# Eight products of the output projection moved to the head of each fox and rwkv step

## The chip, the cores and the metric

The kernel runs on one core of one Trainium2 chip. The metric is the device time of one execution in microseconds; the time of a kernel is the median of its runs. A core has the engines PE (matrix products into PSUM), DVE (vector), ACT (scalar functions), POOL (general) and SP, which here issues the DMA transfers. Each runs its own instructions in order, and they wait for each other on semaphores.

## The reference, cut to what matters

Two blocks of a model run one after the other over 2048 tokens of width 1024. The first is a hybrid layer with five mixers; the second has a sparse attention and a gated recurrence.

```python
def hybrid_layer(x, mem, ...):
    h = rms_norm(x, norm_g)
    proj = h @ w_in
    pa, pb, pc, pd, pm = split_cols(proj, GROUP_COLS)
    ya = spatial_gating(a_u, a_v, sgu_norm_g, sgu_w, sgu_b)
    yb = forgetting_attention(b_q, b_k, b_v, b_f + fox_f_b, fox_q_g, fox_k_g)
    yc = mlstm(...)
    yd = rwkv7_time_mix(...)
    ym = memory_attention(...)
    mixed = jnp.concatenate([y * jax.nn.silu(z) for y, z in branches], axis=-1)
    return x + mixed @ w_out
```

The change touches only the order in which `x + mixed @ w_out` is worked off (`mixed` is 2048 x 1280, `w_out` 1280 x 1024), while attention `yb` ("fox") and recurrence `yd` ("rwkv") are computed.

## The kernel before, in words

The work is staged: input projection, mLSTM and memory attention, then `fox_rwkv_and_gating`, then the second block. The middle stage has 18 **steps**, k = 0 to 17, each a block of instructions for all engines that ends with all engines meeting (L134) and the next step's head releasing them together. Step k does the fox attention of token tile k (128 tokens) against all tiles up to k, in pieces of 512 keys: one piece for k < 4, two for k = 4 to 7, three for k = 8 to 11, four from k = 12; the rwkv front half of tile k; the rwkv back half (the state's update and the outputs) of tile k - 1; gating of tile k + 1; and, for k from 2 to 15, the **output product** of tile k - 2 (`out_product`).

The output product of a tile takes two halves n of 512 columns, each with ten slices of 128 rows j. Numbers are split into a high and a low part, so each (n, j) has three products of 128x128 by 128x512 into one PSUM bank: high x high weight (L1417), low x high weight (L1418), high x low weight (L1420). The weights lie split in HBM; a slice (n, j, a) is 256 KB, a = 0 the high and a = 1 the low part. SBUF has `OUT_SLOTS` = 5 slots (`fox_ow`). L1398 loads the next slice into a slot that the semaphore `o_used` says is free. From k = 3 (`ahead` true, 13 steps) the first five slices, (0,0,0) to (0,2,0), were already loaded and awaited at the end of the step before. DVE adds the bank to x (L1428 of the kernel before), SP stores x of the tile before at the head (L1377) and loads the x of this tile (L1384) once that store has landed.

The order inside a step is written by hand as **places**: each part yields a number between 0 and 1 before a group of instructions, and `together` merges the parts on each engine by that number. Places set the order alone; nothing waits for a place. The other names used below: L1671 is the product of queries and keys of one attention piece, taken by DVE in L1642; L2684 and L2686 are short products of the rwkv back half; L2465, L2468, L2471 are the token shift of the rwkv front half on DVE, whose result ACT (L2427) passes to L2563 and L2564 on PE; L2567 and L2568 lead over DVE and ACT (L2485, L2436) to the decay, L2571, and L2696 is the first product of the recurrence that needs all of this. L2556 are the small products of the solve. L1336 turns the mixers' outputs for the next output product (bank and `fox_mS`, three loads `fox_om` of 128 KB each). L301 to L303 are products of the second projection, a later stage in which 512-wide products stand one behind another.

The head times of the steps k = 3 to 15 are 1449.4, 1515.3, 1590.1, 1662.1, 1735.6, 1810.5, 1892.0, 1973.7, 2056.4, 2142.1, 2230.9, 2316.5 and 2404.2 us; below a step is named by its head's time.

## Time and profile before

| | us |
|---|---|
| median of 3 runs | 5005.95 |
| lowest, highest | 4989.76, 5011.58 |
| the profiled execution, its own time | 5015.02 |
| its span | 5013.4 |
| PE busy | 4250.0 (85%) |
| PE weight load busy | 3149.5 (63%) |
| DVE busy | 2656.4 (53%) |
| ACT busy | 1937.1 (39%) |
| POOL busy | 732.9 (15%) |
| mean granted clock of PE, share of full | 0.857 |

Times in the profile count from the span's start. [...] An idle time stands in square brackets behind an instruction, with what ended it. PE's busy time includes time in which a product is only finishing.

### The profile page before, as it was taken

To read this page: it belongs to the slowest core of one execution; us is meant where nothing else is said; L and a number is where in the kernel's file an instruction comes from. 1 tells how busy PE (TensorE), PEld (TensorE's weight loads), DVE (VectorE), ACT (ScalarE), POOL (GpSimd) and SP (SyncE) were. 2 spreads that over 40 slices of the span, in tenths; PEclk is the share of its full clock that TensorE was granted. 3 is DMA by queue.
4 is the path that set the end of the run, shared out by engine and by line. 5 is a ranking of instruction groups with operands and counts; after the bars stand their busy time and mean duration, and the time that the engine had idled before them with its cause. 6 is when DMAs were issued, how large, how long until landed. Compare 5 with 4: busy or idle time off the path is not lost. (4 is left out here: it accounts for less than half of the span.)

```text
span 5013.4 us, 66174 instructions
## 1 busy us (share of the span) xinstructions
PE 4250.0 (85%) x23522; PEld 3149.5 (63%) x23522; DVE 2656.4 (53%) x5590; ACT 1937.1 (39%) x4022; POOL 732.9 (15%) x755
## 2 busy tenths in 40 slices
PE   7997899985788899989879999977788887877589
PEld 5885777775566666666658888833344444555467
DVE  3113444444566655555411111068889888888546
ACT  3112232323333333333311101034677767767621
POOL 3111111100100000000000000022223333434500
PEclk9998999986588888989889999966578887787789
DMA  5326656664465555454352211210000001010033
GB/s 187 123 108 218 221 201 226 199 214 148 143 215 198 194 172 177 158 173 154 113 183 90 82 66 69 59 60 19 19 20 20 20 20 38 20 39 18 32 136 116
DMA packets 293737, 585.32 MB, mean 117 GB/s; under 512 B 47944, under 2 KB 80364, under 8 KB 293244
## 3 DMA queue, kind: packets, MB, share of 16 engines
q1 hardware_dynamic: 293408, 581.10, 34.1%
q8 instruction: 187, 3.06, 0.3%
q14 instruction: 142, 1.16, 0.1%
HBM read 453.03 MB, written 127.94 MB: 116 GB/s over the span
## 5 line engine op out<-in xcount | busy, mean ns | idle before, releaser
L3051 PE MATMUL ds_big<-ds_ikT,ds_iqT 64*128 64x512 f32 (+3 forms) x608 | 385.2, 767 | 76.3 <-ACT ds_iqT L3028 56.4
L3518 POOL TENSOR_TENSOR ds_E<-ds_bT 128x256 f32<-128x256 f32 x112 | 72.1, 643 | 2410.9 <-ACT ds_bT L3487 2232.1
L301 PE MATMUL g_acc<-g_ws_hi,g_hT_hi 128*128 128x512 f32 (+1 forms) x1024 | 386.9, 378 | 0.0
L302 PE MATMUL g_acc<-g_ws_lo,g_hT_hi 128*128 128x512 f32 (+1 forms) x1024 | 385.3, 376 | 0.0
L303 PE MATMUL g_acc<-g_ws_hi,g_hT_lo 128*128 128x512 f32 (+1 forms) x1024 | 385.2, 376 | 0.0
L529 PE MATMUL mm_big<-mm_gw_hi,mm_ghT_hi 128*128 128x512 f32 (+1 forms) x768 | 322.0, 419 | 30.9 <-PEq L134 30.9
L3107 DVE TENSOR_SCALAR_CACHE_REDUCE ds_seen<-ds_eq,ds_num 128x2048 uint16<-128x2048 uint16 (+13 forms) x224 | 331.3, 1479 | 26.3 <-issue 4.3
L531 PE MATMUL mm_big<-mm_gw_hi,mm_ghT_lo 128*128 128x512 f32 (+1 forms) x768 | 303.2, 395 | 0.0
L530 PE MATMUL mm_big<-mm_gw_lo,mm_ghT_hi 128*128 128x512 f32 (+1 forms) x768 | 302.7, 394 | 0.0
L3147 ACT ACTIVATE ds_signs<-ds_lo,ds_at 128x2048 bf16<-128x2048 uint16 (+13 forms) x224 | 291.3, 1301 | 2.1 <-issue 0.7
L328 DVE COPY g_stage<-g_acc 128x512 f32<-128x512 f32 (+1 forms) x64 | 41.5, 649 | 459.2 <-PE g_acc L303 459.2
L3014 DVE SCALAR_TENSOR_TENSOR ds_score<-ds_rel,ds_iw,ds_score 128x512 f32<-128x512 f32 (+3 forms) x266 | 216.4, 817 | 67.5 <-ACT ds_rel L3035 50.5
L3051 PEld LDWEIGHTS ds_big<-ds_ikT,ds_iqT 64*128 64x128 f32 x608 | 108.4, 235 | 213.8 <-issue 81.2
L347 ACT ACTIVATE g_stage<-g_acc 128x512 f32<-128x512 f32 (+1 forms) x64 | 36.2, 566 | 502.4 <-PE g_acc L303 502.4
L3035 ACT ACTIVATE ds_rel<-ds_big 128x512 f32<-128x512 f32 (+3 forms) x304 | 162.8, 539 | 171.1 <-PE ds_big L3051 94.4
L3626 PEld LDWEIGHTS ds_big<-ds_E 128*128 128x128 f32 x896 | 135.9, 231 | 133.8 <-POOL ds_E L3525 65.9
L303 PEld LDWEIGHTS g_acc<-g_ws_hi,g_hT_lo 128*128 128x128 f32 x1024 | 193.7, 189 | 35.4
L301 PEld LDWEIGHTS g_acc<-g_ws_hi,g_hT_hi 128*128 128x128 f32 x1024 | 193.9, 189 | 35.0
L302 PEld LDWEIGHTS g_acc<-g_ws_lo,g_hT_hi 128*128 128x128 f32 x1024 | 193.9, 189 | 34.8
L3399 PE MATMUL ds_big<-ds_pT,ds_ct 128*128 128x128 f32 x1088 | 168.4, 299 | 50.5 <-ACT ds_pT L3309 50.1
L1627 ACT ACTIVATE fox_pT<-fox_big 128x512 f32<-128x512 f32 (+3 forms) x160 | 85.4, 534 | 325.1 <-PE fox_big L1695 324.9
L1031 PE MATMUL fp_acc<-fp_ws_hi,fp_hT_hi 128*128 128x512 f32 (+1 forms) x528 | 198.1, 375 | 10.4 <-issue 5.3
(550 smaller groups left out, 10117.7 us busy)
## 6 DMA issues: line engine op xcount, KB each, us to landing
fox_ow<-halves SPq DMA_DIRECT2D x600, 256.0 KB, 3.2
mm_ghT_hi<-turned SPq DMA_DIRECT2D x96, 512.0 KB, 4.0
mm_ghT_lo<-turned SPq DMA_DIRECT2D x96, 512.0 KB, 5.1
proj<-g_stage SPq DMA_DIRECT2D x112, 256.0 KB, 2.0
proj<-mm_gstage SPq DMA_DIRECT2D x80, 256.0 KB, 5.0
mm_x<-proj SPq DMA_DIRECT2D x64, 256.0 KB, 3.7
second_raw<-in_w_in SPq DMA_DIRECT2D x56, 256.0 KB, 4.0
proj<-fp_stage SPq DMA_DIRECT2D x48, 256.0 KB, 2.0
```

The lines of the kernel that those rows point to most:

```text
L301: pe.matmul(sums, hT.hi[:, k, tile], wt.hi[:, k, 0:width], start=(k == 0), stop=False)
L302: pe.matmul(sums, hT.hi[:, k, tile], wt.lo[:, k, 0:width], start=False, stop=False)
L303: mm = pe.matmul(sums, hT.lo[:, k, tile], wt.hi[:, k, 0:width], start=False, stop=(k == KD - 1))
L529: pe.matmul(sums, b.hT.hi[:, u % 3, k], wt.hi[:, k, 0:width], start=(k == 0), stop=False)
L530: pe.matmul(sums, b.hT.hi[:, u % 3, k], wt.lo[:, k, 0:width], start=False, stop=False)
L531: m = pe.matmul(sums, b.hT.lo[:, u % 3, k], wt.hi[:, k, 0:width], start=False, stop=(k == KD - 1))
L1031: pe.matmul(sums, hT.hi[:, j % 3, n], ws.hi[:, n, at], start=(n == 0), stop=False)
L3014: d = dve.scalar_tensor_tensor(out=score[:, x:x + wd], in0=rel[:, n % 2, 0:wd], scalar=sg, in1=score[:, x:x + wd], op0=ALU.mult, op1=ALU.add)
L3051: pe.matmul(big[:, n % 2, 0:wd], iqT[o, h // 2], b.ikT[o, x:x + wd], start=True, stop=True)\
L3107: dve.tensor_scalar(seen, hi, cand, 0.0, ALU.is_ge, ALU.add, accum_out=count)
L3147: act.activation(signs, lo, ACT.Sign, bias=now, accum_out=sums[:, bit:bit + 1])
L3399: m = pe.matmul(big[:, 5, h * P:(h + 1) * P], b.ct[:, x // P + t], pT[:, (h * NP + p) % 2, t], start=(p == 0 and t == 0), stop=(x + (t + 1 ...
```

## The change

`out_product` gets another table of places for its n = 0 half when `ahead` is true: j = 0, 1 and the first slice of j = 2 get places 0 to 0.0004, the second slice of j = 2 gets 0.025, and j = 3 to 9 are spread evenly from 0.05. The third product of every (n, j) now has a place of its own, 0.4 of the pitch behind the first two. SP's reload of a slot is placed 0.004 behind the product that frees it.

```diff
--- before.py
+++ after.py
@@ -1365,8 +1365,15 @@
     arrived = (s.ow_in0, s.ow_in1, s.ow_in2, s.ow_in3, s.ow_in4)
     slices = [(n, j, a) for n in range(2) for j in range(OUT_K) for a in range(2)]
     halves = x[:].rearrange("p (n c) -> p n c", n=2)
-    at = lambda n, j: 0.005 + 0.4 * n + 0.37 * j / OUT_K
     cols = lambda n: slice(n * 512, (n + 1) * 512)
+
+    def at(n, j, a=0):
+
+        if n == 0 and j < 3 and ahead:
+            return 0.0002 * j if (j, a) != (2, 1) else 0.025
+        if n == 0 and ahead:
+            return 0.05 + 0.325 * (j - 3 + 0.4 * a) / (OUT_K - 3)
+        return 0.005 + 0.4 * n + 0.37 * (j + 0.4 * a) / OUT_K
 
     def sync(sp):
         yield 0.0
@@ -1377,7 +1384,7 @@
             sp.dma_start(b.x_out[(t - 1) * P:t * P, :], x[:]).then_inc(s.ox_stored, 16)
         for q in range(OUT_SLOTS, len(slices)):
             n, j, a = slices[q - OUT_SLOTS]
-            yield at(n, j + 0.5 * a + 0.5)
+            yield at(n, j, a) + 0.004
             if q == 2 * OUT_SLOTS:
                 if t:
                     sp.wait_ge(s.ox_stored, 16)
@@ -1416,6 +1423,7 @@
                 whi, wlo = wr[:, q % OUT_SLOTS], wr[:, (q + 1) % OUT_SLOTS]
                 pe.matmul(bank, mS.hi[:, j], whi, start=(j == 0), stop=False)
                 pe.matmul(bank, mS.lo[:, j], whi, start=False, stop=False).then_inc(s.o_used, 1)
+                yield at(n, j, 1)
                 landed(pe, q + 1)
                 pe.matmul(bank, mS.hi[:, j], wlo, start=False, stop=(j == OUT_K - 1)).then_inc(s.o_used, 1)
```

Line numbers of the change are higher than those before by 7 in `out_product` (L1417, L1418, L1398, L1384 become L1424, L1425, L1405, L1391), by 8 from its third product on (L1420 becomes L1428, L1671 becomes L1679, L2571 becomes L2579).

PE, the head of step k = 8, before:

```order
L1417 MATMUL fox_big<-fox_ow,fox_mS_hi 128x512
L1418 MATMUL fox_big<-fox_ow,fox_mS_lo 128x512
L1420 MATMUL fox_big<-fox_ow,fox_mS_hi 128x512
L1671 MATMUL fox_big<-second_raw,fox_q 128x512
L2684 MATMUL fox_big<-fox_S,fox_XT 128x128
L2686 MATMUL fox_big<-fox_x,fox_G 128x64 x2
L2684 MATMUL fox_big<-fox_S,fox_XT 128x128
L2686 MATMUL fox_big<-fox_x,fox_G 128x64 x2
L1417 MATMUL fox_big<-fox_ow,fox_mS_hi 128x512
L1418 MATMUL fox_big<-fox_ow,fox_mS_lo 128x512
L1420 MATMUL fox_big<-fox_ow,fox_mS_hi 128x512
L1671 MATMUL fox_big<-second_raw,fox_q 128x512
```

and of the change:

```order
L1424 MATMUL fox_big<-fox_ow,fox_mS_hi 128x512
L1425 MATMUL fox_big<-fox_ow,fox_mS_lo 128x512
L1428 MATMUL fox_big<-fox_ow,fox_mS_hi 128x512
L1424 MATMUL fox_big<-fox_ow,fox_mS_hi 128x512
L1425 MATMUL fox_big<-fox_ow,fox_mS_lo 128x512
L1428 MATMUL fox_big<-fox_ow,fox_mS_hi 128x512
L1424 MATMUL fox_big<-fox_ow,fox_mS_hi 128x512
L1425 MATMUL fox_big<-fox_ow,fox_mS_lo 128x512
L1679 MATMUL fox_big<-second_raw,fox_q 128x512
L2692 MATMUL fox_big<-fox_S,fox_XT 128x128
L2694 MATMUL fox_big<-fox_x,fox_G 128x64 x2
L2692 MATMUL fox_big<-fox_S,fox_XT 128x128
```

Eight products stand ahead of the attention piece and of the short products instead of three. The ninth, L1428, and the three of the next slice follow behind the short ones.

PE, the same step up to the decay's product (L2571 before, L2579 of the change; L2571 and L2572 of the change are L2563 and L2564 before), before:

```order
L2563 MATMUL fox_big<-consts_sb,fox_x 16x128
L2564 MATMUL fox_big<-consts_sb,fox_x 16x128
L1417 MATMUL fox_big<-fox_ow,fox_mS_hi 128x512
L1418 MATMUL fox_big<-fox_ow,fox_mS_lo 128x512
L1420 MATMUL fox_big<-fox_ow,fox_mS_hi 128x512
L2567 MATMUL fox_big<-fox_lo,fox_loT 128x256
L2568 MATMUL fox_big<-fox_lo,fox_loT 128x256
L1671 MATMUL fox_big<-second_raw,fox_q 128x128
L1417 MATMUL fox_big<-fox_ow,fox_mS_hi 128x512
L1418 MATMUL fox_big<-fox_ow,fox_mS_lo 128x512
L1420 MATMUL fox_big<-fox_ow,fox_mS_hi 128x512
L1417 MATMUL fox_big<-fox_ow,fox_mS_hi 128x512
```

and of the change:

```order
L1679 MATMUL fox_big<-second_raw,fox_q 128x512
L2571 MATMUL fox_big<-consts_sb,fox_x 16x128
L2572 MATMUL fox_big<-consts_sb,fox_x 16x128
L1424 MATMUL fox_big<-fox_ow,fox_mS_hi 128x512
L1425 MATMUL fox_big<-fox_ow,fox_mS_lo 128x512
L2575 MATMUL fox_big<-fox_lo,fox_loT 128x256
L2576 MATMUL fox_big<-fox_lo,fox_loT 128x256
L1679 MATMUL fox_big<-second_raw,fox_q 128x128
L1428 MATMUL fox_big<-fox_ow,fox_mS_hi 128x512
L1424 MATMUL fox_big<-fox_ow,fox_mS_hi 128x512
L1425 MATMUL fox_big<-fox_ow,fox_mS_lo 128x512
L1428 MATMUL fox_big<-fox_ow,fox_mS_hi 128x512
```

Between the two rwkv pairs stand two products instead of three, the third one behind them, and then three more; up to the decay's product 18 have been issued in place of 15.

SP, the head of the same step, before:

```order
L1377 DMA x<-fox_ox 128x1024
L1598 DMA fox_z<-proj 128x256
L1398 DMA fox_ow<-halves 128x512
L1305 DMA fox_om<-mixed 128x256
L1306 DMA fox_om<-mixed 128x256
L1307 DMA fox_om<-mixed 128x256
L1398 DMA fox_ow<-halves 128x512 x4
L1384 DMA fox_ox<-in_x 128x1024
```

and of the change:

```order
L1384 DMA x<-fox_ox 128x1024
L1405 DMA fox_ow<-halves 128x512 x5
L1606 DMA fox_z<-proj 128x256
L1391 DMA fox_ox<-in_x 128x1024
L1405 DMA fox_ow<-halves 128x512
L1305 DMA fox_om<-mixed 128x256
L1306 DMA fox_om<-mixed 128x256
L1307 DMA fox_om<-mixed 128x256
```

The first five reloads come straight behind the store of x, and z, the load of x and the three loads for the turn come after them.

## Rows read from the trace of the kernel before

**Rows 1.** Timeline, PE and DVE, head of the step of 1735.6.

```profile
1735.63 0.77 PE L1417 MATMUL fox_big<-fox_ow,fox_mS_hi 128*128 128x512 f32 x1 [2.18 <-PEq L134]
...
1736.62 0.63 PE L1420 MATMUL fox_big<-fox_ow,fox_mS_hi 128*128 128x512 f32 x1
...
1737.04 1.91 PE L1671 MATMUL fox_big<-second_raw,fox_q 65*128 65x512 f32 x2
...
1738.68 1.26 DVE L2471 TENSOR_TENSOR fox_x<-fox_x,fox_pv 128x1056 f32<-128x1056 f32 x1
...
1740.07 0.69 DVE L1642 CUSTOM_DVE_ANT_0 fox_L<-fox_big,consts_sb 128x512 f32<-128x512 f32 x1
```

**Rows 2.** Stretches: start:end, us, busy PE, PEld, DVE, ACT, POOL, clock, DMA, GB/s.

```profile
1515.30:1543.30 28.00, 26.59 (x93) 20.47 (x94) 15.65 (x40) 12.91 (x31) 0.00 (x0) 0.59 0.68 233
1590.10:1618.10 28.00, 26.02 (x125) 18.91 (x125) 15.92 (x40) 13.02 (x31) 0.00 (x0) 0.83 0.73 246
1735.60:1763.60 28.00, 25.75 (x128) 18.43 (x128) 16.36 (x40) 13.43 (x31) 0.00 (x0) 0.87 0.74 246
1810.50:1838.50 28.00, 27.93 (x114) 20.30 (x114) 17.14 (x44) 13.78 (x31) 0.00 (x0) 0.68 0.70 238
1892.00:1920.00 28.00, 27.90 (x108) 20.06 (x109) 17.33 (x44) 13.89 (x31) 0.00 (x0) 0.67 0.70 234
2142.10:2170.10 28.00, 26.82 (x88) 18.41 (x89) 17.29 (x44) 12.76 (x27) 0.00 (x0) 0.63 0.65 223
2230.90:2258.90 28.00, 27.05 (x123) 19.14 (x124) 18.54 (x48) 14.55 (x32) 0.00 (x0) 0.81 0.72 246
2316.50:2344.50 28.00, 26.36 (x129) 19.01 (x130) 18.81 (x48) 14.68 (x32) 0.00 (x0) 0.88 0.72 245
2404.20:2432.20 28.00, 27.44 (x115) 18.41 (x116) 15.26 (x38) 11.26 (x23) 0.00 (x0) 0.80 0.55 182
```

**Rows 3.** Timeline, PE: first L2696 of six steps.

```profile
1542.98 0.38 PE L2696 MATMUL fox_big<-fox_S,fox_XT 128*128 128x128 f32 x1
...
1613.93 0.38 PE L2696 MATMUL fox_big<-fox_S,fox_XT 128*128 128x128 f32 x1
...
1759.57 0.49 PE L2696 MATMUL fox_big<-fox_S,fox_XT 128*128 128x128 f32 x2
...
1836.84 0.39 PE L2696 MATMUL fox_big<-fox_S,fox_XT 128*128 128x128 f32 x2
...
2173.85 0.39 PE L2696 MATMUL fox_big<-fox_S,fox_XT 128*128 128x128 f32 x2
...
2257.97 0.27 PE L2696 MATMUL fox_big<-fox_S,fox_XT 128*128 128x128 f32 x1
```

**Rows 4.** Stretches of a head, a hollow and the second projection, columns as rows 2.

```profile
1810.50:1818.00 7.50, 7.43 (x21) 5.72 (x22) 6.85 (x13) 4.33 (x7) 0.00 (x0) 0.50 0.65 210
2152.60:2159.50 6.90, 5.75 (x28) 3.88 (x26) 5.23 (x17) 2.72 (x6) 0.00 (x0) 0.99 0.82 279
2571.80:2575.80 4.00, 4.00 (x12) 3.13 (x11) 1.81 (x4) 0.73 (x2) 0.00 (x0) 0.50 0.44 135
2575.80:2580.00 4.20, 4.20 (x23) 3.54 (x22) 0.00 (x0) 0.04 (x1) 0.00 (x0) 0.98 0.02 4
2605.30:2610.00 4.70, 4.70 (x13) 3.73 (x12) 0.69 (x1) 1.08 (x2) 0.00 (x0) 0.50 0.42 126
```

**Rows 5.** Timeline: L2571 on PE in two steps, first L1642 of another.

```profile
1748.27 0.70 PE L2571 MATMUL fox_big<-fox_wa,consts_sb 128*128 128x256 f32 x2
...
1826.23 1.05 PE L2571 MATMUL fox_big<-fox_wa,consts_sb 128*128 128x256 f32 x2
...
2234.27 0.69 DVE L1642 CUSTOM_DVE_ANT_0 fox_L<-fox_big,consts_sb 128x512 f32<-128x512 f32 x1 [0.38 <-PE fox_big L1671]
```

**Rows 6.** Waits of PE from 1449 to 2480 us: total, times, longest.

```profile
PE fox_big L1420 <- DMA fox_ow<-halves: 5.6, 8, 1.3
...
PE fox_big L1417 <- DMA fox_ow<-halves: 4.4, 7, 1.4
```

## The prediction

> **What bounds the kernel now.** I read the granted clock first, then the timelines of the step heads, then the waits. A step begins where all engines are released together; its first product waits 2.18 us for that [rows 1]. The first 28 us of each of the 13 steps of the change are in the stretches by engine [rows 2]: PE is busy 25.8 to 27.9 us of 28 while its granted clock is only 0.59 to 0.88, and DVE is busy for 15 to 19 us. So TensorE is full, and it is full because it is slow. [...] The table has nine rows; four of its values stand for two steps each (0.83, 0.87, 0.68, 0.67), 13 in all. The sum of 1 - c is 0.41 + 2x0.17 + 2x0.13 + 2x0.32 + 2x0.33 + 0.37 + 0.19 + 0.12 + 0.20 = 3.19, so **179 us at the low clock**. Every step starts low. It is low for 7.3 us in the best steps with two pieces of attention, and for some 18 us in the four steps with three pieces. The two worst rows (0.59, 0.63) are steps that rose, fell again and stayed low: 23.0 against 9.5 us in the next step, and 20.7 against 10.6 us, together 23.6 us in second stretches. That leaves 155 us in the first stretches.
>
> **What low clock costs.** The row at which I measure is L2696, the first products of the recurrence after its chain through ACT and DVE [rows 3]. From the head to it the step of 1515.3 takes 27.7 us, the next one (1590.1) 23.8: 3.9 us for 13.5 us more of low clock, 0.29 per us. The steps of 2142.1 and 2230.9: 31.8 against 27.1, 4.7 us for 10.1, or 0.46. From the last two-piece step (1735.6: 24.0) to the first with three (1810.5: 26.3): 2.4 us for 17.9 - 7.3 = 10.6 us, or 0.22, and that still holds the third piece's own work. It is under a half because DVE soon is next: it is busy 6.85 of the first 7.5 us of a step [rows 4].
>
> **Part 1: eight products at the head.** PE's order shows eight products in a row, then the attention piece L1671. Today it is three, then L1671. At the low clock a product starts every 0.43 us (L1420 at 1736.62, L1671 at 1737.04 [rows 1]), so the block is 3.4 us, and with L1671 (1.91 us) 5.3 us without a gap. Today the head is a mixture: three, L1671, twelve short products, three, and the clock stays low though in the step of 1810.5 PE counts as busy 27.93 of 28 us [rows 2]. What a gapless run does, the second projection shows: its 512-wide products ran at the low clock for 4.0 us in one place, at 0.98 right behind, and for 4.7 us in another [rows 4]. I take 4.4 us for every step, 13 x 4.4 = 57 us in place of 155: **98 us less at the low clock**. Bounds of the price: 0.22 and 0.46. I take 0.25, near the lower, since 4 x 13.6 = 54 of the 98 us lie in the three-piece steps, whose own row is 0.22. Gain: 98 x 0.25 = **24 us** (bounds 22 and 45).
>
> The eighth product needs the fifth slice, and all five were awaited in the step before, so nothing new is waited for. The products are moved, not added. L1671 and the short products of the rwkv back half get five more ahead of them (2.1 us low), L2563 six more; up to L2571 there are now 18 where 15 stood. Those three, 0.7 us at the full clock (half of 0.43 each), come off PE's work later in the step, but what hangs on L2571 waits for them where PE sets it: in the four three-piece steps, **3 us** lost.
>
> **Part 2: what the block delays.** L1671 ends 3.3 us after the head today (1738.95) and DVE takes it at 4.5, right behind L2471 [rows 1]. With 2.1 us more ahead it ends at 5.5 at the low clock, or near 4.9 if the clock rises at 4.4. DVE, in order, then stands 0.4 to 1.0 us; with 0.4 us in nine steps I lose **4 us**. In the four steps with four pieces DVE takes L1671 before L2471 (2234.27, a wait of 0.38 us [rows 5]). There it is 1.4 us later, but what follows it, L2563 on PE, was late on PE's own account and comes sooner; I count nothing, bound 4 x 1.4 = 6 us.
>
> **Part 3: the slices' loads.** SP now issues the loads into the first freed slots directly behind the store of x, ahead of z and of the 384 KB for the turn, and the load of x comes before the tenth slice. Its new wait, for the store of x, stands in front of all this; the store was issued 0.14 us after the head and lands in about 3 us, and SP gets there only after the eighth product, at 3.4 us: nothing. Ahead of the slice that product ten needs (about 6 us after the head) lie 0.5 + 0.5 MB; at the 210 GB/s of the first 7.5 us [rows 4] that is 4.9 us, issued from 0.2 us on: in time, barely. Today PE loses 5.6 + 4.4 us to late slices [rows 6]. Wider pitch (0.046 of a step for 0.037) gives each slot more time. Gain **2 us**, bounds +6 (half a us in each step) and -8.
>
> **Part 4: third product 0.4 of a pitch later.** It lets L1671, L2556 or a transpose go one product (0.2 us) sooner, and itself falls into the wait behind. The work is the same: zero, bounds -3 and +3.
>
> **Sum:** -24 + 3 + 4 - 2 = **-19 us**. The profiled execution took 5015.0 us (span 5013.4, the rest outside it), 9 us above the median of 5006.0; from the median I get **4987 us**. The three runs lie 22 us apart, about 0.4%, so 0.5% (25 us) is what I call told apart from no change.
>
> **The rivals.**
>
> *More is gained.* The clock rises, stays up, and the price is nearer 0.46, as in the four-piece steps: 98 x 0.4 = 39 us, and the 23.6 us of second stretches vanish at 0.4: 9 more. 5006 - 48 = 4958. For it: the steps that fell again are the dearest rows. Against: DVE's share.
>
> *The clock falls again.* After the block there is less dense work left, while ACT and DVE work through the decay: between 2152.6 and 2159.5 PE, just raised to the full clock, was busy 5.75 of 6.9 us [rows 4], and half of that step's 20.7 low us came after that. A PE that is fast from 4.4 us on reaches that hollow sooner and with a wider pitch. Such a fall costs 3.9 to 4.7 us [rows 3]. If five steps more than today fall, 5 x 4.3 = 22 us and the gain is gone: 5006. What decides is whether PE has work in the 7 us before L2571. [...]
>
> *DVE hides it.* If the chain through DVE and ACT sets L2571 in every step, an early clock buys nothing. L2571 comes 12.7 us after the head in the step of 1735.6 and 15.7 in that of 1810.5 [rows 5]; 3 us lie open in four steps at least, which speaks against. It would give 4 to 8 us: 5000.
>
> *Slower: the block is only in the way.* If the clock doesn't rise sooner (the rise depends on something else than a gapless run), five more products of 0.43 us stand ahead of everything in each step: 13 x 2.1 = 28 us, 5034. It decides if the low stretch still lasts beyond about 7 us in most steps. Against it: both rises in the second projection.
>
> [...]
>
> **How the numbers follow.** My forecast (a gain of 8 to 33 us) 0.48; more gained 0.17; falling again 0.17; hidden by DVE 0.11; slower 0.07. Faster by over 0.5% means below 4981: some 0.19 of the forecast and all of the second case, 0.36. Slower by over 0.5%, above 5031: half of the last case and a little of the third, 0.05. Within: 0.59. The range goes from the second case's 4960 to 5012, which takes in the re-fall and DVE cases; outside are the slower case and the extremes.
>
> **What would show it.** In the stretches of 28 us from each head the granted clock should be about 0.92 (4.4 us low), above all in the three-piece steps (0.68 now), whose L2696 should come 2 to 4 us sooner than now, and L2571 near 13 us after the head. DVE's first L1642 should start 0.4 to 1.0 us later. Waits of the products for their slices should be below the 10 us of now, and none of them in the first 6 us. The forecast is wrong if the clock in those 28 us doesn't rise to 0.85 on average (from 0.755), if it rises and L2696 doesn't move, or if steps grow later than at L2696.

## The result, and the profile after

The changed kernel takes **5027.05 us** (median of 20 runs, 5012.19 to 5045.57), the kernel before 5005.97 us (median of 20 runs on the same chip, 4989.56 to 5027.65). The ratio is 1.0042, with a 95% interval of 1.0027 to 1.0056: slower by 21 us. The forecast was 4987 us with a range from 4960 to 5012; the measured time lies outside it, on the other side of no change. Of all runs in this document one was a slow one (7080.81 us at a granted clock of 0.705, a run of e6_before_outside below, whose others have 0.855 or more), and it is left out.

| | before | after |
|---|---|---|
| median | 5005.97 | 5027.05 |
| the profiled execution, its own time | 5015.02 | 5014.98 |
| span of the profile | 5013.4 | 5013.4 |
| mean granted clock of the profile | 0.857 | 0.860 |

The two profiled executions happen to be equally long: that of before is 9 us above its median, that of after 12 us below. So the totals of the two profiles are not compared here, only their steps. Twelve of the 13 steps can be measured from head to head (from 1439.9 to 2421.6 us after, from 1449.3 to 2404.1 before; times "behind the head" count from a step's first product, up to 0.15 us later). They take 981.6 us after and 954.8 before, 26.8 us more; a step ahead of them that the block doesn't touch (one head at 1308.7 us before and 1305.7 after) was 6.9 us shorter in the profile after, and behind the twelve 17.5 us are regained in stages that the change leaves alone.

In steps, the two-piece ones (k = 4 to 7) got 13.0 us longer together (2.4, 3.3, 3.1, 4.2), the three-piece ones (k = 8 to 11) 13.2 us shorter (2.0, 3.3, 4.7, 3.2), the four-piece ones (k = 12 to 14) 21.8 us longer (3.9, 9.8, 8.1), and the step k = 3 got 5.0 us longer. The change works in some steps and harms in others.

First the clock, as [rows 2] shows it for the kernel before. It is given as a share of PE's full speed, and the clock records of both traces hold two shares only, 1.00 and 0.50 (94 stretches of each before, 100 of each after). So a mean of c over 28 us means 56(1 - c) us at 0.50, the low clock. The stretches of 28 us behind the heads of the steps, columns as there, after:

```profile
1511.00:1539.00 28.00, 24.15 (x91) 18.04 (x93) 15.66 (x40) 12.81 (x31) 0.00 (x0) 0.70 0.72 245
1588.20:1616.20 28.00, 26.22 (x104) 19.51 (x104) 15.84 (x40) 13.05 (x31) 0.00 (x0) 0.68 0.75 251
1740.20:1768.20 28.00, 26.03 (x88) 18.50 (x88) 16.37 (x40) 12.86 (x30) 0.00 (x0) 0.65 0.72 245
1819.30:1847.30 28.00, 26.52 (x119) 19.43 (x120) 16.88 (x44) 13.55 (x31) 0.00 (x0) 0.78 0.74 253
1898.80:1926.80 28.00, 26.50 (x147) 19.66 (x149) 17.68 (x48) 14.19 (x33) 0.00 (x0) 0.92 0.77 265
1977.20:2005.20 28.00, 26.39 (x145) 19.41 (x146) 17.45 (x45) 14.25 (x32) 0.00 (x0) 0.92 0.77 264
2137.70:2165.70 28.00, 25.33 (x83) 17.52 (x85) 17.20 (x44) 12.32 (x27) 0.00 (x0) 0.68 0.64 226
2230.40:2258.40 28.00, 25.50 (x85) 17.66 (x87) 17.33 (x44) 12.68 (x27) 0.00 (x0) 0.68 0.67 227
2421.70:2449.70 28.00, 27.46 (x147) 19.76 (x149) 16.27 (x42) 11.52 (x24) 0.00 (x0) 0.94 0.60 198
```

Two things are to be seen. The three rows at 0.92 to 0.94 are what was forecast for all. And the other rows are at 0.65 to 0.78, most of the two-piece steps lower than before (0.65 at 1740.2 for 0.87 at 1735.6; only the first row is higher, 0.70 for 0.59). Over all 13 stretches the mean is 0.754 as before, which by 56(1 - c) is 179 us at the low clock in both. The low clock went away at one place and came back at another. Where, the step of 1740.2 shows in three pieces:

```profile
1740.20:1745.80 5.60, 5.55 (x12) 3.77 (x13) 4.22 (x6) 4.33 (x7) 0.00 (x0) 0.50 0.77 255
1745.80:1752.60 6.80, 6.14 (x29) 3.87 (x28) 6.34 (x17) 0.37 (x1) 0.00 (x0) 0.98 0.91 289
1752.60:1766.20 13.60, 12.35 (x35) 9.23 (x36) 5.12 (x17) 7.04 (x18) 0.00 (x0) 0.51 0.64 226
```

The clock rises 5.8 us after the head, where it was 7.5 before. Then it **falls again** after 6.8 us at full speed and stays low for 13.6 us. Read in this way, the clock rises 2.8 to 5.8 us after the head in all 13 steps (6.9 to 18.6 us before), and in 10 of them it is low again 10.7 to 15.4 us behind the head (two before, at 12.7 and 17.5 us). The three that stay up are those of 1898.8, 1977.2 and 2421.7. In the three four-piece steps that fall the second low stretch is the longest, 20.5 us, from about 14 to 34.5 us after the head.

What PE does from the head up to the fall, from its timeline:

```profile
1740.25 0.77 PE L1424 MATMUL fox_big<-fox_ow,fox_mS_hi 128*128 128x512 f32 x1 [2.18 <-PEq L134]
...
1743.80 1.91 PE L1679 MATMUL fox_big<-second_raw,fox_q 65*128 65x512 f32 x2
...
1751.38 0.51 PE L1424 MATMUL fox_big<-fox_ow,fox_mS_hi 128*128 128x512 f32 x1 [0.18 <-DMA fox_ow<-halves]
...
1753.85 0.79 PE L1428 MATMUL fox_big<-fox_ow,fox_mS_hi 128*128 128x512 f32 x1 [1.74 <-DMA fox_ow<-halves]
1754.44 1.06 PE L2579 MATMUL fox_big<-fox_wa,consts_sb 128*128 128x256 f32 x2
```

The block goes as planned: eight products, from the second on 0.43 us from start to start, and L1679 directly behind. (Each counts as busy for 0.63 us, the first for 0.77, past the start of the next, as L1420 does in [rows 1].) Between it and the decay's products (L2579, the L2571 of before) PE has many short products and ten more of the output product, and ahead of the last of these, a third product, it stands for 1.74 us, waiting for the slice. The clock falls 0.7 us into this wait. The waits of PE over the 13 steps (total, times, longest), where [rows 6] had 5.6 and 4.4:

```profile
PE fox_big L1428 <- DMA fox_ow<-halves: 12.6, 12, 1.7
...
PE fox_big L1424 <- DMA fox_ow<-halves: 8.0, 13, 1.2
```

So 20.6 us of waiting for slices instead of 10.0, and nearly all of it stands in the **hollow**, the stretch between 8 and 15 us after the head. In the four-piece steps there is another wait in it, for DVE, of 1.1 to 1.5 us just ahead of the decay's product, and the clock falls during this one in the three of them that fall:

```profile
PE fox_big L2579 <- DVEq L2499: 4.9, 5, 1.5
```

Before had such waits too (0.95 to 1.6 us), so they are not new. What the clock costs shows at the first products of the recurrence, L2704 (the L2696 of [rows 3]):

```profile
1539.28 0.49 PE L2704 MATMUL fox_big<-fox_S,fox_XT 128*128 128x128 f32 x2
...
1768.91 0.49 PE L2704 MATMUL fox_big<-fox_S,fox_XT 128*128 128x128 f32 x2
...
1921.26 0.38 PE L2704 MATMUL fox_big<-fox_S,fox_XT 128*128 128x128 f32 x2
...
2173.39 0.39 PE L2704 MATMUL fox_big<-fox_S,fox_XT 128*128 128x128 f32 x2
...
2265.91 0.38 PE L2704 MATMUL fox_big<-fox_S,fox_XT 128*128 128x128 f32 x2
```

From the first product of their steps (1740.25 above) the second, fourth and fifth are 28.7, 35.6 and 35.4 us; before, the same steps had 23.9, 31.7 and 27.1. The first row's step (k = 4) has 28.2 for 27.6, in both with a fall. In the step of 1898.8, whose clock stayed up, it is 22.4 us, where before it was 26.9.

The sums in 28 us are equal, and yet the steps are longer, because 28 us don't show all of it. Over the twelve whole steps the low clock from the head to the first rise went from 143 to 52 us, and all the low clock behind the first rise from 81 to 203 us. The two have different prices. A straight-line fit over the twelve steps in each of the twelve traces of the experiments below, 144 steps without the two kernels compared here (one constant for each k, one for the block, two for added products ahead of and behind the decay), gives 0.30 us of step per us of the first kind and 0.42 of the second, with standard errors of 0.02 and 0.01, and for the block itself 0.25 us a step with an error of 0.21, which can't be told from nothing. By these prices, an estimate from one trace of each kernel, the change gains 27 us at the heads, loses 51 behind the rises and 3 by the block, 27 us longer in all; measured are 26.8.

### The profile page after: what moved, and what is told of

It reads as the page before. It is cut to its first block and busy times, and to the rows that moved or that the text cites. A ratio compares the mean times of both kernels' runs of the same rounds, so it can differ in the third digit from the quotient of the medians.

```text
span 5013.4 us, 66174 instructions
## 1 busy us (share of the span) xinstructions
PE 4246.5 (85%) x23522; PEld 3146.7 (63%) x23522; DVE 2653.0 (53%) x5590; ACT 1935.7 (39%) x4022; POOL 736.4 (15%) x755
## 5 line engine op out<-in xcount | busy, mean ns | idle before, releaser
L303 PEld LDWEIGHTS g_acc<-g_ws_hi,g_hT_lo 128*128 128x128 f32 x1024 | 193.5, 189 | 35.4
L3634 PE MATMUL ds_big<-ds_E 128*128 128x128 f32 x896 | 156.5, 329 | 60.6 <-POOL ds_E L3533 42.1
```

The lines of the kernel that those rows point to most:

```text
L303: mm = pe.matmul(sums, hT.lo[:, k, tile], wt.hi[:, k, 0:width], start=False, stop=(k == KD - 1))
L3634: m = pe.matmul(big[:, 6 + l % 2, h * P:(h + 1) * P], E[:, l % 2, h], E[:, l % 2, h], start=True, stop=True)
```

## The experiments

The leading theory: the **block** (the eight products at the head) raises the clock early, but the products that were moved to the head are missing in the stretch ahead of the decay's products, and there the clock falls again, and stays low for longer than it had gained at the head. The rivals: the third product's own place and SP's new order cost; the late slices make the hollow; the block is only in the way. All twelve kernels ran beside the kernel before, in three groups (e1 to e4, e5 to e8, e9 to e12; its median was 5004.81, 5008.03 and 5010.66 us in them). The change itself was not run again in these groups, so a difference to it is one between groups, whose own medians of before lie up to 5 us apart. "Low" is 56(1 - c), summed over the 13 stretches of 28 us from each step's first product; some stretches printed below begin up to 0.5 us earlier or later, which moves their sum by up to 6 us. "Falls" are steps whose clock rose and was low again within 18 us of the head. "Slices" is PE's waiting for slices in `out_product`.

| kernel | median | ratio to before, 95% | low, us | falls | slices, us |
|---|---|---|---|---|---|
| before | 5005.97 | | 179 | 2 | 10.0 |
| the change | 5027.05 | 1.0027 to 1.0056 | 179 | 10 | 20.6 |
| e1_no_block | 4999.84 | 0.9974 to 1.0016 | 217 | 1 | 11.9 |
| e2_thirds_together | 5021.59 | 1.0022 to 1.0059 | 196 | 10 | 18.4 |
| e3_three_piece_only | 4992.84 | 0.9963 to 0.9999 | 164 | 4 | 16.0 |
| e4_loads_later | 5019.91 | 1.0020 to 1.0057 | 196 | 9 | 18.8 |
| e5_repeats_in_hollow | 4975.22 | 0.9916 to 0.9960 | 56 | 0 | 10.6 |
| e6_before_outside | 4999.05 | 0.9963 to 1.0003 | 157 | 4 | 15.0 |
| e7_five_at_head | 5010.87 | 0.9990 to 1.0028 | 163 | 10 | 36.7 |
| e8_denser | 5002.45 | 0.9966 to 1.0003 | 118 | 12 | 28.6 |
| e9_zero_products | 4971.95 | 0.9893 to 0.9951 | 56 | 0 | 8.3 |
| e10_repeats_behind | 5044.36 | 1.0058 to 1.0110 | 205 | 12 | 19.3 |
| e11_repeats_no_block | 5002.74 | 0.9959 to 0.9998 | 126 | 0 | 9.5 |
| e12_one_repeat | 4990.86 | 0.9956 to 0.9988 | 115 | 5 | 15.0 |

The last three columns are from one profiled execution each, which can lie 20 us from the median. Which steps fall differs somewhat from one execution to the next, so a difference of two or three falls says little.

### The parts of the change alone

e1_no_block takes the four lines of the block out of `at`:

```diff
     def at(n, j, a=0):
-        if n == 0 and j < 3 and ahead:
-            return 0.0002 * j if (j, a) != (2, 1) else 0.025
-        if n == 0 and ahead:
-            return 0.05 + 0.325 * (j - 3 + 0.4 * a) / (OUT_K - 3)
         return 0.005 + 0.4 * n + 0.37 * (j + 0.4 * a) / OUT_K
```

> The changed kernel without the block at the head: all products are at the even places of before, but the third one of each three still stands 0.4 of a pitch behind the first two, and SP still goes by the new order. If the block causes the loss (theory: the clock that rises early falls again in the hollow before the decay's product), this is the kernel before within 8 us (about 5006), with two or three of the 13 steps that fall again and 170 to 190 us of low clock in the first 30 us of the steps. If the third product's place or SP's order costs (rival), it is as slow as the changed kernel, about 5027, with the late slices of that kernel (some 20 us of waits).

It is the kernel before within the interval. The new place of the third product and SP's new order cost nothing that can be told; the loss is the block's. Its profile misses one number that was expected: 217 us at the low clock in place of 170 to 190. That execution took 5021.7 us, 22 above its median, and several of its steps simply rose late.

e2_thirds_together keeps the block and sends each later third product directly behind its first two:

```diff
-                yield at(n, j, 1)
+                if n == 0 and j == 2 and ahead:
+                    yield at(n, j, 1)
                 landed(pe, q + 1)
```

> The changed kernel with its block, but from there on each third product right behind its first two again, in the order of SP unchanged. If the block causes the loss, the time stays near 5027 (5017 to 5037), the clock still falls again 10 to 16 us after the head in 8 or more of the 13 steps. If the third product's waits just before the decay's product make the fall (rival), those waits go and the falls with them: fewer than 5 falls and 5006 or less.

Ten falls, 5021.6 us: the third product's place doesn't make them.

e4_loads_later takes two kinds of transfers out of the hollow, the load of x and the loads for the next step's recurrence:

```diff
-            if q == 2 * OUT_SLOTS:
+            if q == (17 if ahead else 2 * OUT_SLOTS):
...
-            yield 0.15
+            yield 0.45
             n = rwkv_loads(B, sp, s.r_ahead, proj, i + 1, s.shifted)
```

> The changed kernel, with the transfers that are not needed early taken out of the stretch before the decay's product: the two loads for the next step's recurrence (1 MB) at 0.45 of a step instead of 0.15, the load of x (0.5 MB) seven slices later. If the late slices, with the DMA engines 91 per cent busy, make the hollow in which the clock falls, the waits for slices in these steps go from 20.6 us to under 10, at most 4 of 13 steps fall again and the time is about 5000. If the hollow is in the places of the products themselves (rival), the waits go down but 8 or more steps fall and the time stays within 8 us of 5027.

Neither side is quite right. The waits for slices did not go below 10 us, they stayed at 18.8, and so did the falls:

```profile
PE fox_big L1428 <- DMA fox_ow<-halves: 17.5, 12, 3.5
...
PE fox_big L1424 <- DMA fox_ow<-halves: 1.3, 4, 0.5
```

The large loads were not what the slices waited for. What was not moved is the order on SP in front of the awaited slice. SP's issues in the step of 1740.2 of the change:

```profile
1747.88 0.43 SPq L1305 DMA_DIRECT2D fox_om<-mixed  x1
...
1749.31 3.16 SPq L1405 DMA_DIRECT2D fox_ow<-halves  x5
```

The slice that PE waits for until 1753.85 is the first of these five. The last product that reads its buffer starts at 1747.56 and ends at 1747.96. SP issues the three loads for the turn first (L1305 to L1307), and the slice 1.4 us after that end. It lands 4.5 us after its issue. No run moved these three loads, so how much of the waits is SP's order and how much the few buffers stays open. That the waits make the falls is left undecided by this run too, since it didn't take them away.

### Where the block gains

e3_three_piece_only has the block only in the steps k = 8 to 11:

```diff
+    blocked = 6 <= t < 10
+
     def at(n, j, a=0):
-        if n == 0 and j < 3 and ahead:
+        if n == 0 and j < 3 and blocked:
             return 0.0002 * j if (j, a) != (2, 1) else 0.025
-        if n == 0 and ahead:
+        if n == 0 and blocked:
             return 0.05 + 0.325 * (j - 3 + 0.4 * a) / (OUT_K - 3)
```

> The block only in the four steps with three pieces of attention (k = 8 to 11), everywhere else the even places. In the changed kernel these four were 2.0, 3.3, 4.7 and 3.2 us shorter than before, all the others longer. If an early clock is worth its price where it stays up (theory), this gives 13 us less than the first run of this call, about 4993 if that one is at 5006, and those four steps stay 78 to 82 us long. If the four steps only looked short because of what the steps ahead of them left (rival), the time is that of the first run.

4992.8 us, 12 less than before in its group and 7 less than e1, where 13 were expected; the intervals of e1 and e3 overlap. The four steps took 82.5, 78.5, 79.1 and 81.3 us. e6_before_outside is the same with all other steps word for word as before the change (the two lines `yield at(n, j, a) + 0.004` and `yield at(n, j, 1)` only where `blocked`):

> The block and the even places of the change only in the four steps with three pieces; in all other steps the products and SP's loads exactly as before the change. The three-piece-only run before this was at 4993, with its nine other steps in the even form whose late third products cost the four-piece steps 6 us in the profile. If that is so, this gives 4988 (4980 to 4996), faster than both. If the form outside does not matter (rival), 4993, the same as that run; above 5000 if that gain was chance.

It was expected at 4988 and came to 4999, 9 less than before in its group, with an interval that takes in no change. So the better form outside bought nothing that can be told. Where the clock in a step is shows why this design is a gamble. The same step, k = 9, in e3 and then in e6:

```profile
1884.60:1912.60 28.00, 26.78 (x151) 19.45 (x149) 17.21 (x48) 14.11 (x33) 0.00 (x0) 0.93 0.78 264
```

```profile
1883.00:1911.00 28.00, 26.90 (x100) 19.15 (x101) 16.71 (x43) 13.39 (x31) 0.00 (x0) 0.68 0.74 246
```

The program of this step is the same in both; only steps ahead of it differ. In e3 one of the four blocked steps fell, in e6 three did (82.9, 81.5, 82.6 and 81.8 us). The block with nothing added in the hollow keeps the clock in some steps and loses it in others, and the intervals of the two runs overlap: what it is worth in these four steps alone stays open between nothing and 13 us.

e7_five_at_head makes the block smaller, slices 0 to 2 (five products), the rest evenly behind:

```diff
-        if n == 0 and j < 3 and ahead:
-            return 0.0002 * j if (j, a) != (2, 1) else 0.025
+        if n == 0 and j < 2 and ahead:
+            return 0.0002 * j if (j, a) != (1, 1) else 0.025
         if n == 0 and ahead:
-            return 0.05 + 0.325 * (j - 3 + 0.4 * a) / (OUT_K - 3)
+            return 0.05 + 0.325 * (j - 2 + 0.4 * a) / (OUT_K - 2)
```

> The changed kernel with five products at the head instead of eight (three slices), the other eight slices of the first half at even places. If the loss comes from the products that are missing before the decay, it is smaller with three products fewer moved: 5 to 8 of 13 steps fall again and the time lies near 5012 (5004 to 5020). If a block of any size that raises the clock early brings the fall (rival), 10 or more fall and it stays near 5022 to 5027. If five are too few to raise the clock, it rises as before at 7 us or later and the time is near 5006.

The time, 5010.9, is the theory's (5012), the count of falls, ten, the rival's. They are the ten of the other kernels in number only: five of them last 3.4 us or less of low clock, where the change's last 6.8 to 20.5. The count was the wrong thing to forecast; the sum at the low clock, 163 us for the change's 179, goes with the time.

### The hollow itself

e5_repeats_in_hollow changes nothing of the order. It sends the third product of slices 3 to 5 four times, which needs no load:

```diff
                 landed(pe, q + 1)
+                if n == 0 and 3 <= j < 6 and ahead:
+                    for _ in range(3):
+                        pe.matmul(bank, mS.hi[:, j], wlo, start=False, stop=False)
                 pe.matmul(bank, mS.hi[:, j], wlo, start=False, stop=(j == OUT_K - 1)).then_inc(s.o_used, 1)
```

> The changed kernel with nine products more in the stretch between the block and the decay's products: in each of the 13 steps the third product of slices 3, 4 and 5 is sent four times instead of once (no load more; the three terms of the low part are counted four times in the sum, so the output differs a little from the reference). At the full clock this is 9 x 0.22 x 13 = 26 us of products more. If the clock falls because TensorE has too little to do there, the falls in the first 16 us of the steps go from 10 of 13 to 4 or fewer, and with some 4 us saved by each the time is about 5025 or less in spite of the added work. If the falls come from something else (rival), 8 or more stay and the added work is paid in full, much of it at the low clock: 5055 or more.

**4975.2 us**: 117 products more, and the kernel is 52 us faster than the change and 33 faster than before. Not one of the 13 steps falls. The step that corresponds to 1740.2 above:

```profile
1728.00:1756.00 28.00, 27.21 (x148) 20.38 (x150) 16.81 (x44) 13.84 (x32) 0.00 (x0) 0.93 0.78 264
```

The direction was expected (5025 or less), a gain over the kernel before was not.

e10_repeats_behind is the control: the same nine repeats with `6 <= j < 9`, behind the decay's products.

> The same nine repeats as in the run at 4975, but of slices 6, 7 and 8, behind the decay's products instead of ahead of them (the output differs a little from the reference by the low parts counted four times). If the place is what counts, the clock falls in 8 or more of 13 steps at 10 to 16 us as in the changed kernel and the time is 5035 to 5055, the added products on top. If more dense work anywhere in the step does it (rival), the time is below 4990.

5044 us (six runs), 17 more than the change. Twelve falls. The step's 28 us, and in it the stretch at the full clock before the fall:

```profile
1739.80:1767.80 28.00, 26.66 (x93) 19.21 (x94) 16.34 (x40) 12.70 (x30) 0.00 (x0) 0.68 0.72 244
1744.10:1750.80 6.70, 6.10 (x30) 4.00 (x29) 5.59 (x15) 1.51 (x5) 0.00 (x0) 1.00 0.97 308
```

So it is not more work that helps, but work at this place. The same nine products are worth -52 us ahead of the decay and cost +17 us behind it.

e11_repeats_no_block asks whether the block is needed at all. It is the kernel before with repeats of the third product of slices 2 to 4 (`2 <= j < 5`), which there stand ahead of the decay.

> The kernel before, without the block, with nine repeats in each of the 13 steps, of the third product of slices 2, 3 and 4 (the three slices ahead of the decay's products there; the output differs a little from the reference by the low parts counted four times). If the block is needed for the early rise and the repeats only hold the clock, the steps with three pieces still rise late (at 10 us or more) and the time is 4995 to 5020. If the repeats alone give the gain and the block nothing (rival), 4975 or less.

5002.7 us, 8 less than before in its group. No step falls, but they rise late; a three-piece step:

```profile
1880.70:1908.70 28.00, 26.55 (x114) 19.21 (x114) 17.36 (x44) 13.76 (x31) 0.00 (x0) 0.79 0.70 230
```

It is at 0.79, where 0.67 stood before; its clock rises 11.7 us after the head, 18.3 before, so the repeats also bring the rise forward somewhat. The two-piece steps rise at 3.7 to 9.8.

e12_one_repeat is e5 with `range(1)`.

> The run at 4975 with one repeat of each of the three third products instead of three: 3 products more in a step, not 9. If every bit of work in the hollow counts in proportion, 5 to 8 of 13 steps fall and the time is near 5000 (4990 to 5010). If the hollow needs only a little more, at most 3 fall and the time is 4970 or less, since 17 us of products less are added. If the nine repeats worked by something else than filling, 8 or more fall and it stays at 5020 to 5030.

4990.9 us and five falls. Three products more in a step are enough for eight steps, not for all.

The four cases together are the answer to the whole question. Ratios to the kernel before in the same group:

| | no repeats | nine repeats ahead of the decay |
|---|---|---|
| **no block** | 1 | 0.9979 |
| **block** | 1.0042 | 0.9938 |

(The nine repeats are those of slices 2 to 4 without the block and 3 to 5 with it.) Alone the block loses 21 us and the repeats gain 8, with an interval from 1 to 21. Together they gain 33. The early rise is worth much only if it is kept.

e8_denser tries to fill the hollow with the products that are needed anyhow. It has the later loads of e4 and the slices behind the block closer together:

```diff
         if n == 0 and ahead:
-            return 0.05 + 0.325 * (j - 3 + 0.4 * a) / (OUT_K - 3)
+            places = (0.05, 0.075, 0.1, 0.125, 0.15, 0.2, 0.26, 0.375, 0.4)
+            return places[j - 3] + 0.4 * a * (places[j - 2] - places[j - 3])
```

> The run with the later loads (5020), and in addition slices 3 to 7 closer together behind the block (0.025 of a step apart instead of 0.046), so that five pairs and not three stand before the decay's products. If it is the places that leave the hollow empty, the falls go to 5 or fewer of 13 and the time to 5000 or less. If the five buffers cannot be refilled faster (rival; the waits for slices rose to 19 us when the other loads were moved), PE waits for slices for over 30 us in these steps, 8 or more fall, and the time is 5025 or more.

5002.5 us, 17 less than e4, but again neither side's numbers: twelve falls, most of them only 3.4 us long (118 us of low clock for 196), and 28.6 us of waiting for slices. PE is busy for less of the stretch than in any step of the change with three pieces:

```profile
1879.80:1907.80 28.00, 25.07 (x120) 18.33 (x121) 17.24 (x44) 13.78 (x31) 0.00 (x0) 0.86 0.71 235
```

More real products in the hollow help the clock, but with five buffers and this order on SP their slices don't come in time.

### A version that beats both kernels

e9_zero_products fills the hollow without touching the result and without a slice. A block of zeros that the constants hold already is multiplied with 384 of their columns, into the bank of the running sum:

```diff
+                if n == 0 and 3 <= j < 6 and ahead:
+                    pe.matmul(bank[:, 0:3 * P], c.all[:, CAUSAL0:CAUSAL0 + P], c.all[:, 0:3 * P], start=False,
+                              stop=False)
                 landed(pe, q + 1)
                 pe.matmul(bank, mS.hi[:, j], wlo, start=False, stop=(j == OUT_K - 1)).then_inc(s.o_used, 1)
```

> The changed kernel with three products that add exactly zero in each of the 13 steps: ahead of the third product of slices 3, 4 and 5 a block of zeros of the constants is multiplied with 384 columns of them in plain f32, into the sum's bank; it reads no slice and waits for none. All outputs stay as they are. If it is enough that TensorE has anything to do in the hollow, this holds the clock as the nine repeats did: at most 3 of 13 falls, 50 to 75 us of low clock in the first 30 us of the steps, and 4975 (4965 to 4990), faster than both kernels. If it takes the dense 512-wide products or full data (rival), 8 or more falls stay and the time is 5030 or more.

**4971.95 us**, 0.9922 of before (0.9893 to 0.9951): 39 us faster than before and 55 faster than the change, the fastest of all, from six runs only. Its stretches of 28 us in three steps (two, three and four pieces), and the hollow of the first:

```profile
1724.20:1752.20 28.00, 27.29 (x141) 19.52 (x142) 16.61 (x44) 13.15 (x32) 0.00 (x0) 0.91 0.79 264
1797.00:1825.00 28.00, 26.59 (x145) 19.51 (x145) 16.72 (x46) 13.42 (x32) 0.00 (x0) 0.93 0.79 263
...
2114.50:2142.50 28.00, 26.99 (x141) 19.29 (x141) 17.86 (x48) 14.10 (x32) 0.00 (x0) 0.93 0.76 254
1729.60:1737.60 8.00, 7.89 (x35) 4.89 (x33) 6.77 (x19) 1.58 (x3) 0.00 (x0) 1.00 0.93 315
```

The hollow is full (7.89 of 8.00 us, for 6.14 of 6.80), and the clock stays at 1.00 in it. On PE's timeline the zero products (L1428 in this kernel) stand where the waits for the slices were:

```profile
1731.30 0.81 PE L1428 MATMUL fox_big<-consts_sb 128*128 128x384 f32 x2
1731.65 0.69 PE L1431 MATMUL fox_big<-fox_ow,fox_mS_hi 128*128 128x512 f32 x1
...
1734.87 0.91 PE L1428 MATMUL fox_big<-consts_sb 128*128 128x384 f32 x2
1735.32 0.69 PE L1431 MATMUL fox_big<-fox_ow,fox_mS_hi 128*128 128x512 f32 x1
...
1736.31 0.81 PE L1428 MATMUL fox_big<-consts_sb 128*128 128x384 f32 x2
1736.99 0.50 PE L1431 MATMUL fox_big<-fox_ow,fox_mS_hi 128*128 128x512 f32 x1
...
1747.23 0.49 PE L2707 MATMUL fox_big<-fox_S,fox_XT 128*128 128x128 f32 x2
```

and PE waits for slices for 5.3 + 3.0 us in all 13 steps instead of 20.6:

```profile
PE fox_big L1424 <- DMA fox_ow<-halves: 5.3, 10, 1.4
PE fox_big L1431 <- DMA fox_ow<-halves: 3.0, 5, 1.7
```

L2707 is the L2704 of the change: 23.3 us after this step's first product (1723.92), for 28.7. The twelve steps take 927.5 us, 54 less than in the change.

## Why the prediction was wrong

**Part 1, the early rise: right.** The clock was to rise 4.4 us after the head in every step; it rises at 2.8 to 5.8 us, 4.3 on average. Where nothing follows, the three-piece steps reach L2704 after 22.4 and 22.9 us for 26.9 and 27.6: 4.5 and 4.7 us sooner, more than the 2 to 4 that were said. L2579 comes 13.2 to 13.6 us after the head in the three-piece steps, near the 13 of the forecast, for 15.7 and more before.

**Part 1, "57 in place of 155": the step that failed.** The sum took the time to the first rise for all the low clock in a step. The text had the fall as a rival and gave its reason, too: a PE that is fast from 4.4 us on reaches the hollow sooner. It then kept to the two falls of before, with 0.17 for more of them. The eleven steps of before that do not fall rose at 7 to 19 us; they said nothing of a step that rises at 4.4 us and has fewer products of the output product between the head's and the decay (10 for 12). Which of the two counts more, the earlier rise or the missing products, no run separates. Ten steps fell where two had. So the low clock behind the first rises, a term that the sum left as it was, grew by 122 us over twelve steps, about 51 us of time at the fitted price of 0.42, against the 27 gained at the heads. The rival was also priced too low: it added five falls at 4.3 us. Eight were added, and from the change to e9 ten falls less are 54 us in the twelve steps, 5.4 us each. With these two numbers the forecast's own sum gives -19 + 8 x 5.4 = +24 us, 5030, for 5027 measured. This arithmetic is done behind the result; the number of falls is counted in the trace of the change, and their price is that of e9, with its zero products paid for in it.

**The 179 us: right.** The sum of 3.19 was multiplied by 56, for a low clock that is half of the full one. No run shows PE's clock as a frequency; what the traces show is the shares 0.50 and 1.00, and by the clock records the low time in the 13 stretches is 179 us before and 179 after. Products of 128x512 started 0.43 us apart at 0.50 and 0.23 us apart at 1.00 in the second projection (2573.64 to 2575.35 and 2576.12 to 2578.87 of before); half of 0.43 was taken for them.

**The price of the low clock: in its bounds.** 0.25 us per us was taken, between 0.22 and 0.46. From before to e9 123 us of low clock less gave 39 us, 0.31, with 19 us of zero products added (39 of them; the three of the step above take 0.35, 0.45 and 0.68 us), part of which lie in what were PE's waits. From the change to e9 it is 54 us of steps for 143 us over the twelve whole steps, 0.38. At the head, where the forecast's 98 us lay, the fit gives 0.30. So the 24 us were there, and the change got them: 91 us less at the heads of twelve steps, worth 27. It lost them again behind the rises.

**Part 2, what the block delays: right in kind, small in size.** 0.4 us were taken for DVE's first L1650 in a two-piece step. The rows of the step of 1740.2 and of a four-piece step, as [rows 1] and [rows 5] have them for before:

```profile
1745.75 0.69 DVE L1650 CUSTOM_DVE_ANT_0 fox_L<-fox_big,consts_sb 128x512 f32<-128x512 f32 x1 [1.18 <-PE fox_big L1679]
```

```profile
2235.16 0.69 DVE L1650 CUSTOM_DVE_ANT_0 fox_L<-fox_big,consts_sb 128x512 f32<-128x512 f32 x1 [1.66 <-PE fox_big L1679]
```

5.5 us after the step's first product for 4.4, and DVE stands 1.18 us. In the four-piece step the wait grew from 0.38 to 1.66 us, 1.3 as the bound had it (1.4). It can't have cost much: e9 has the same head, its DVE waits 1.17 us at the same place, and it is faster than both kernels.

**Part 3, the loads: wrong.** A gain of 2 us was taken, waits below the 10 us of now. They rose to 20.6, 11 us more, beyond the bound of 8. In the first 6 us hardly any stands (the earliest begins at 5.9), as was said; they come later, when the products behind the block want slices faster than SP and five buffers bring them. The DMA engines' share is 0.91 in the stretch before the fall. e4 shows that it is not the large loads beside them; e9 has 8.3 us of them left, with its other work in the place of the rest. Whether the falls come from the waits or from the missing products can't be told apart fully: both leave PE with less to do in the same stretch. A wait alone is not enough: in e12 the step of 1894.5 has one of 1.7 us, from 12.1 us after the head on, and its clock stays up.

**Part 4, the third product: right.** e1 has its new place without the block and is the kernel before, e2 has its old place with the block and is the change, each within its interval.

**The rivals.** DVE did not hide the gain (the steps that stay up are 3.3 and 4.7 us shorter). The slower case, the block only in the way, had the right sign for a wrong reason: it asked for a clock that doesn't rise sooner, and it rises sooner in all 13 steps. "The clock falls again" was the mechanism, at 0.17 and on the wrong side of its own price. The chance of slower, 0.05, was too small because that rival was given five falls and no more.

## What to carry to other kernels

A clock that is raised early has to be kept: when dense work is moved to the front of a step, look at what is left in the stretch that it came from, at the full clock, before adding up the gain (here 91 us less of low clock at the heads brought 122 us more behind the rises). Steps of the old kernel, whose clock rose later and which had more work there, are no evidence that the new ones will stay fast. And where an engine runs out of work for a moment in front of a long chain, test with work that does nothing (products with a block of zeros into a running sum): it costs a few lines, needs no transfer, shows at once what the stretch is worth, and here it was itself the best version, 0.8% faster than before. And a sum over a fixed stretch behind the head can hide what moves past its end: measure whole steps as well.

## What the runs showed of the hardware

- Work that adds nothing made the program faster: 117 repeated products gave -52 us against the same kernel without them, 39 zero products -55 us (medians of different groups). The products with zeros in plain f32 held the clock as well as repeats of real ones: 56 us at the low clock in the 13 stretches and no fall, in e9 and in e5.
- The low clock has a price that depends on where it lies: 0.30 us of step per us between the head and the first rise, 0.42 behind it (the fit above, 144 steps of twelve traces).
- The share of busy time doesn't tell a step that will fall from one that won't. In the change, two stretches of 10.2 us from just behind the rise, of the steps of 1819.3 and 1898.8:

```profile
1824.40:1834.60 10.20, 8.78 (x44) 5.84 (x42) 7.86 (x25) 3.42 (x8) 0.00 (x0) 0.99 0.96 305
1902.90:1913.10 10.20, 8.79 (x40) 5.59 (x39) 8.03 (x23) 3.75 (x10) 0.00 (x0) 0.99 0.97 325
```

  Behind the first the clock fell for 6.8 us, behind the second it didn't. e3 and e6 show the same for one and the same program of a step. What decides between them no run here shows.
- The spread of a kernel's own runs goes with its clock. Two runs of e9 with mean clocks of 0.866 and 0.877 took 4991.8 and 4945.6 us, about 4 us per 0.001; over the 23 runs of before in the same group it is 2.7. The falls that differ from run to run are thus likely a part of why 20 runs of one kernel lie 0.7% apart, but that was not tried by itself.
